# The dot products of the expert rows read h from a PSUM copy instead of from SBUF

**Trace summary.** One profiled execution on the slowest core, in us unless ns is written; L12 is line 12 of the kernel. 1 busy time (PEld: TensorE's weight loads), 2 busy tenths in 40 slices (PEclk: granted clock), 3 DMA queues, 4 the chain that ended last, 5 costly groups with the idle time before them and its releaser, 6 DMA issues.

```text
span 3589.1 us, 36978 instructions
## 1 busy us (share of the span) xinstructions
PE 2097.2 (58%) x10961; PEld 1210.5 (34%) x10961; DVE 2057.4 (57%) x4889; ACT 607.6 (17%) x1073; POOL 2339.1 (65%) x2096
## 2 busy tenths in 40 slices
PE   6535567664766647657485566765577664760054
PEld 5433334333334323343242333433333432330011
DVE  1287833788247870668517783378825687078800
ACT  2310231112201141101310022111320114100000
POOL 1027866668666776668756686677866677667775
PEclk9666578865888558875698756886588855885578
DMA  5259899998999989999899989999899998999998
GB/s 206 81 195 413 288 351 413 392 383 294 380 412 399 351 309 411 411 401 336 320 413 398 413 297 347 413 397 377 300 382 411 391 353 297 408 410 339 363 411 338
DMA packets 318131, 1274.46 MB, mean 355 GB/s; under 512 B 35808, under 2 KB 37600, under 8 KB 301536
## 3 DMA queue, kind: packets, MB, share of 16 engines
q0 software_dynamic: 294912, 1073.87, 78.6%
q1 hardware_dynamic: 23008, 198.03, 13.6%
HBM read 1269.66 MB, written 2.10 MB: 354 GB/s over the span
## 4 chain that ended last, share of the span: by engine, by line
POOL 26%; issue 22%; DMA 21%; PE 15%; DVE 10%; ACT 4%; DVEq 0%; POOLq 0%; ACTq 0%
POOL ring L422 19%; DMA ring<-in_v_dram,stage_v 11%; DMA ring<-in_u_dram,stage_u 8%; POOL ring L443 7%; PE acc L700 6%; DVE ring L1282 3%; PE pa L483 3%; PE pa L495 3%; DMA w_ring<-in_w_blocks_dram 2%; PE pb L469 2%; DVE top_i L1198 1%; PE yp L654 1%; PE yp L600 1%; DVE scr L1203 1%; DVE pos L1198 1%
## 5 line engine op out<-in xcount | busy, mean ns | idle before, releaser
L422 POOL DMA_INDIRECT ring<-in_u_dram,stage_u x1024 | 1324.0, 1293 | 453.6 <-issue 297.7
L443 POOL DMA_INDIRECT ring<-in_v_dram,stage_v x1024 | 992.3, 969 | 557.1 <-issue 299.0
L1282 DVE CUSTOM_DVE_ANT_0 ring<-ring,h_dot 128x1024 f32<-128x1024 f32 x1024 | 1214.9, 1223 | 227.9 <-DMA ring<-in_u_dram,stage_u 197.4
L700 PE MATMUL acc<-ring,spread 128*32 128x512 f32 x4096 | 639.9, 762 | 368.3 <-DMA ring<-in_v_dram,stage_v 367.8
L483 PE MATMUL pa<-hT,w_ring 128*128 128x128 f32 x3584 | 444.4, 288 | 50.5 <-DVE hT L1017 27.5
L483 PEld LDWEIGHTS pa<-hT,w_ring 128*128 128x128 f32 x3584 | 434.3, 203 | 89.2 <-issue 89.2
L700 PEld LDWEIGHTS acc<-ring,spread 128*32 128x32 f32 x4096 | 142.6, 128 | 782.5 <-issue 775.9
L469 PE MATMUL pb<-consts,scr 128*128 128x128 f32 (+1 forms) x552 | 144.0, 410 | 366.8 <-ACT scr L833 313.2
L495 PE MATMUL pa<-w_ring,hT 128*128 128x384 f32 (+1 forms) x768 | 277.9, 525 | 102.0 <-DMA w_ring<-in_w_blocks_dram 66.3
L1194 DVE MAX8 top<-scr 128x8 f32<-128x128 f32 x256 | 52.7, 279 | 413.2 <-ACTq L898 410.9
L469 PEld LDWEIGHTS pb<-consts,scr 128*128 128x128 f32 (+1 forms) x552 | 97.8, 206 | 523.1 <-issue 522.6
(11 more groups left out here) (156 smaller groups left out, 2185.2 us busy)
## 6 DMA issues: line engine op xcount, KB each, us to landing
w_ring<-in_w_blocks_dram SPq DMA_DIRECT2D x104, 1536.0 KB, 9.6
w_ring<-in_w_blocks_dram SPq DMA_DIRECT2D x24, 1024.0 KB, 9.1
ring<-in_u_dram,stage_u POOLq DMA_INDIRECT x1024, 8.1
ring<-in_v_dram,stage_v POOLq DMA_INDIRECT x1024, 10.4
x_all<-in_x_dram SPq DMA_DIRECT2D x4, 512.0 KB, 12.3
out_dram<-x_all SPq DMA_DIRECT2D x4, 512.0 KB, 6.7
w_kf<-in_w_in_kf_dram SPq DMA_DIRECT2D x8, 152.0 KB, 11.1
ffn_gain<-in_ffn_g_dram SPq DMA_DIRECT2D x2, 512.0 KB, 13.1
```

Of the source, the lines that this page charges most:

```text
L422: pool.indirect_dma_start(out=ring[:, u_slot(i, j), :], out_offset=None, in_=u_d, in_offset=bass.IndirectOffsetOnAxis(ap=stage_u[:, i * G ...
L443: pool.indirect_dma_start(out=ring[:, v_slot(i, j), :], out_offset=None, in_=v_d, in_offset=bass.IndirectOffsetOnAxis(ap=stage_v[:, i * G ...
L700: mm = nc.tensor.matmul(acc[j * QUAD:(j + 1) * QUAD, c * 512:c * 512 + 512], spread[:, q % 2, j, first:first + QUAD], ring[:, v_slot(i, j) ...
L1282: nc.vector.tensor_tensor_reduce(row, row, h_dot[:], 1.0, 0.0, ALU.mult, ALU.add, dots[:, i * G + j:i * G + j + 1]).then_inc(s_dot, 1)
```

**Timings so far.**

| from the page | before |
|---|---|
| busy: TensorE, VectorE, ScalarE, GpSimd | 2097.2, 2057.4, 607.6, 2339.1 us |
| share of the span | 58%, 57%, 17%, 65% |
| granted TensorE clock, mean | 0.714 |
| rate of the DMA, mean; best of 40 slices | 355 GB/s; 413 GB/s |
| issue of a gather of `u` (L422), of `v` (L443), mean | 1293 ns, 969 ns, 1024 each |
| dot on VectorE (L1282), mean | 1223 ns, 1024 of them, 227.9 us idle before them, 197.4 of it for rows of `u` |
| ScalarE copy out of PSUM (L841), mean | 541 ns, most of 128x512 |
| chain of waits, by line | GpSimd's issue of `u` rows (L422) 19%, landing of `v` rows 11%, of `u` rows 8%, GpSimd's issue of `v` rows (L443) 7%, sums of `v` (L700) 6%, dots (L1282) 3% |

**Task.**

```python
D_MODEL = 1024; SEQ = 512; DEPTH = 2
PEER_HEADS = 8; PEER_N_KEYS = 128; PEER_TOPK = 16; PEER_CHUNK = 128

def peer_ffn(h, w_query, keys1, keys2, u, v):
    ...
    best, pos = lax.top_k(cand_score, PEER_TOPK)
    expert_id = jnp.take_along_axis(cand_id, pos, axis=-1)
    gates = jax.nn.softmax(best, axis=-1)
    ...
    def chunk(args):
        xi, ids, g = args
        act = jnp.einsum('cd,chkd->chk', xi, u[ids], preferred_element_type=jnp.float32)
        a = jax.nn.gelu(act, approximate=False) * g
        return jnp.einsum('chk,chkd->cd', a.astype(v.dtype), v[ids])

    return lax.map(chunk, (xc, idc, gc)).reshape(b, s, d)

def reference(x, ...):
    for l in range(DEPTH):
        h = rms_norm(x, attn_norm_g[l])
        x = x + hybrid_mixer(h, ...)
        h = rms_norm(x, ffn_norm_g[l])
        x = x + peer_ffn(h, ...)
    return rms_norm(x, final_norm_g)
```

**Change tried.** ScalarE, at the end of each step, waits until `add_experts` has read the sums of the tile before out of `acc` and until `h_dot` of this tile is written, and copies `h_dot` into `acc`. The dots read `acc` in place of `h_dot`, and the first of a tile waits for that copy. `acc` is free between `add_experts` and the first sum of the next tile's `v` rows, and those begin only when all dots are done. Nothing else is changed.

```diff
--- before.py
+++ after.py
@@ -317,6 +317,7 @@
         s_gel = sem("s_gel")
         s_coef = sem("s_coef")
         s_idsf = sem("s_idsf")
+        s_hot = sem("s_hot")
         s_idT = sem("s_idT")
         s_coefT = sem("s_coefT")
         s_spread = sem("s_spread")
@@ -945,6 +946,10 @@
                 norm_squares(n + 1, (n + 1) % TILES)
                 links[0] = 0
                 rsqrt(n + 1, 1, stat[:, 4:5], stat[:, 8:9])
+                act.wait_ge(s_acc_free, n + 1)
+                act.wait_ge(s_h, 4 * n + 4)
+                past()
+                nc.scalar.copy(acc[:], h_dot[:]).then_inc(s_hot, 1)
 
             norm_squares(0, 0)
             rsqrt(0, 1, stat[:, 4:5], stat[:, 8:9])
@@ -1275,11 +1280,11 @@
             def dot_rows(m, i):
 
                 if i == 0:
-                    dve.wait_ge(s_h, 4 * m + 4)
+                    dve.wait_ge(s_hot, m + 1)
                 for j in range(G):
                     row = ring[:, u_slot(i, j), :]
                     dve.wait_ge(s_row[u_slot(i, j)], u_landed(m, i))
-                    nc.vector.tensor_tensor_reduce(row, row, h_dot[:], 1.0, 0.0, ALU.mult, ALU.add,
+                    nc.vector.tensor_tensor_reduce(row, row, acc[:], 1.0, 0.0, ALU.mult, ALU.add,
                                                    dots[:, i * G + j:i * G + j + 1]).then_inc(s_dot, 1)
 
             def add_experts(m):
```

**Outcome.** Run time went down by 2.6%.

The changed kernel took 3497.44 us (median of four runs, 3494.17 to 3499.96); the kernel before, timed beside it, 3589.8 us (3582.75 to 3598.75). The ratio is 0.9741, with a 95% interval of 0.9717 to 0.9765: 2.6% faster, 92 us. The profiled execution has a span of 3498.0 us.

What follows compares the result with a forecast made beforehand. The row stream, with GpSimd's gathers held by dots with both inputs in SBUF, was taken to pace the kernel. 13 us for each of seven tiles (91) plus 14 in the last tile gave 105 us: 3483 us, range 3430 to 3550.

Steps and rivals of the forecast that it cites:

- The main cause: Row stream during the dots: a dot with both inputs in SBUF makes GpSimd wait; without it, a gather every 1.24 us.
- The next limit in the attention half: Attention half of a tile's dots: VectorE, busy 85 of 95 us, leaves only about 10 us a tile to win.
- The first half: The 108 us before the attention half: DMA at 403 GB/s, near 413, so 3 us a tile to win.
- The last tile, dots alone: Last tile's dots, 354 GB/s for 180 us: 403 to 413 would save about 20 us, of which 14 taken.
- What follows the dots only moves earlier: After the dots: the second row stream, at the DMA's full rate, only moves earlier.
- The copy and the dots' length: Eight ScalarE copies, about 1 us each, cost nothing or 1 us a tile; a dot should stay as long.
- The way to the other side: Reading acc slows each dot by 60 ns: 1024 dots cost some 60 us, half exposed, 3620 us; slower had chance 0.03.

**Why the prediction was right.**

The prediction was 3483 us, 105 us below the median then known; the kernel took 3497.4 us, 92 us below the kernel before timed beside it (ratio 0.9741, 0.9717 to 0.9765), inside the range of 3430 to 3550.

**The main cause.** A dot of VectorE whose two inputs both lie in SBUF holds up nearly every gather that GpSimd begins while it runs; with h in PSUM it doesn't. The issue of a gather of a `u` row fell from a mean of 1293 ns, in the kernel before, to 954:

```profile
L422 POOL DMA_INDIRECT ring<-in_u_dram,stage_u x1024 | 1324.0, 1293 | 453.6 <-issue 297.7
```

With the copy into PSUM and its semaphore kept, but the dots reading SBUF again, the ratio was 1.0009 (0.9987 to 1.0031) and the gather took 1274 ns: the whole gain is the operand's. With both inputs of a dot from the same ring slot in SBUF, h left out, the gathers were held again (1263 ns), so it is not the buffer of h or its place. What is held back is the row stream: while dots run back to back, one every 1.145 us, a gather began every 2.29 us before and can begin every 1.24 us after.

The Trainium skill, page "SBUF — State Buffer", section "Who interferes with whom", states the same rule: a VectorE instruction with two SBUF inputs contends with a GpSimd instruction that reads SBUF, because its second input comes through the read interface that the two engines share, and one with at most one SBUF input (outside the two-port modes) does not. The gather reads its row numbers from `stage_u`, which lies in SBUF; that it is this read that waits is not shown. The traces agree with the rule: gathers begun within dots that read PSUM took 0.94 to 0.97 us, those begun within dots with both inputs in SBUF up to 1.99 us.

**The next limit in the attention half.** The last 64 of a tile's 128 dots run beside the attention heads of the next. The prediction took VectorE for the next limit there, because it was busy 85 of 95 us, and allowed 10 us a tile. Right: the last 64 dots of a step went from 100.5 to 90.0 us (against other traces with these dots from SBUF, 98.3 to 99.1 us, it is 8 to 9 us), VectorE is busy 87 of 90 us there, and the DMA, at 370 GB/s, is still short of its best. With only the last 64 dots of each tile reading PSUM the ratio was 0.9816, 66 of the 92 us. With dots over half of the columns the same stretch took 79.0 us at 403 GB/s: VectorE was the limit, and the DMA is next behind it.

**The first half.** The first 64 dots run beside the mixer. The prediction took 3 us a tile, 21 in all, from the distance of 403 to 413 GB/s. This term was mis-sized: it gave 0.2 us a tile (107.3 to 107.1). The rows wait for the DMA, which also brings the mixer's weights there (11 of the 44 MB that it moved in step 4's first half). GpSimd's busy time fell from 71 to 57 us in it without moving an end, and its wait for the dots to free ring slots rose by about as much. GpSimd's waits in step 4's first half, before and after (total us, times, longest):

```profile
POOL ring L422 <- DVE dots L1282: 22.2, 6, 8.2
...
POOL ring L423 <- DVE dots L1287: 37.9, 10, 7.8
```

With only the first 64 dots of each tile reading PSUM the ratio was 0.9953, about 17 us, and none of that came from this stretch (107.7 us); the last tile's dots alone took 162.6 us there.

**The last tile, dots alone.** Forecast 14 us by a cautious cut of about 20; it gave 21 (183.4 to 162.6 us), the stream going from 354 to 409 GB/s. Nothing but the stream and the dots runs there, so the full distance to the DMA's rate could be taken. The size of this term is less sure than the difference looks: with all dots from SBUF the same stretch took 174.3 us (the copy kept, the dots from SBUF) and 176.6 us (each dot row times row) in two other traces, which makes it 12 to 14.

**What follows the dots only moves earlier.** The prediction let the second row stream, of `v`, move as it is, at the DMA's full rate. The first part held nearly: from the last dot to the addition of the sums 208.1 us became 208.8, 5 us lost in all. The full rate did not hold right behind the dots. The `v` gathers now begin 17 us ahead of a tile's last dot, and 4 us before, but that buys nothing: the ring fills with `v` rows and GpSimd then waits for the first sum. The wait, and the DMA's rate of 229 GB/s in the 45 us behind the last dot (330 in the same 45 us before the change, 1739.8 to 1784.8 us of that trace), are the head start given back:

```profile
POOL ring L444 <- PE acc L701: 18.6, 3, 18.0
```

(the waits of GpSimd in those 45 us of step 4 in the changed kernel: total us, times, longest).

**The copy and the dots' length.** Forecast about 1 us a copy and no or 1 us of delay a tile, dots unchanged. Measured 1.02 us a copy, VectorE waited for it 0.9 us in the whole kernel, and a dot took 1218 ns against 1223. The prediction read a slope from 512 columns with an input in PSUM (0.68 us) and 1024 with both in SBUF (1.22 us), two points of different operands; it came out, as a dot over 512 columns with an input in PSUM took 0.685 us. The way to the other side, slower reads of PSUM, did not occur.

The terms thus add up to 73 + 21 + 3 + 1 - 5 - 2 = 91 us where 70 + 14 + 21 were forecast: the two large mechanisms right, one term wrong by nearly its whole 21 us. That the total missed by 13 us only is in part luck: the attention half and the last tile gave 10 us more than forecast in this pair of traces, and other traces with dots from SBUF give less for both. The terms of a few us cannot be told from scatter: the start to the first dot, which the change doesn't touch, took 249.2 to 255.5 us in the seven traces.

**What to carry to other kernels.**

When an instruction of GpSimd takes two lengths in a trace (0.94 and 1.99 us here), lay VectorE's timeline beside it and look at where the operands of the overlapping instruction lie: moving one of two SBUF inputs to PSUM frees GpSimd at the price of a copy, here 1 us of an idle engine for 128 dots. Price it by stretch and not by the sum of the held time: the issues shrank by 347 us in all and the kernel by 92, because where the DMA is near its best rate (403 of 413 GB/s here) a held issue costs nothing, and elsewhere the gain ends at the next engine's busy share.

**What the runs showed of the hardware.**

- The hold has a simple form. In the kernel before some 640 of the 1024 `u` gathers began within a dot (from its start to the reading of its sum, 1.15 us later), and over nine tenths of them ended 0.88 to 0.90 us after the end of that dot, wherever in it they had begun; in the run in which each dot was row times row, nine tenths of some 640. Some that began in the first 0.04 us of a dot were not held and took 0.94 us (4 in the kernel before, 37 in the other). So a gather waits at its start until the running dot is over, and then takes its usual time, even if the next dot has begun. With back-to-back dots, one every 1.145 us, that locks one gather to two dots: one every 2.29 us.
- It works one way here: the 641 dots of the kernel before that began while a gather ran took 1.21 to 1.25 us, as ever. The same page of the Trainium skill, section "SBUF: two separate sides", says that whichever starts first gets the shared ports for the whole instruction and the other blocks; for the gather the traces agree, for the dot no run here shows it held.
- Whether a stream of SBUF dots is slowed depends on its phase. Once every dot waits for its row it starts just behind a gather and holds the next by hundredths of a us (0.96 to 0.98 us): with the first 64 dots of the last tile reading PSUM, the last 64 ran at 409 GB/s from SBUF. The last 64 dots of a step took 98.2 to 103.0 us in the seven steps of the kernel before and 90.0 us in each of the changed kernel. In four runs of each, the kernel before scattered over 0.45% and the changed kernel over 0.17%; that the phase is the cause of this scatter is a guess and was not tested.
